# Rotary products finished on GpSimd, a head pair and a convolution moved later, and more filler matmuls in one router

**Trace summary.** One profiled execution on the slowest core, in us unless ns is written; L12 is line 12 of the kernel. 1 busy time (PEld: TensorE's weight loads), 2 busy tenths in 40 slices (PEclk: granted clock), 3 DMA queues, 4 the chain that ended last, 5 costly groups with the idle time before them and its releaser, 6 DMA issues.

```text
span 1310.1 us, 19372 instructions
## 1 busy us (share of the span) xinstructions
PE 1270.8 (97%) x7551; PEld 816.5 (62%) x7551; DVE 559.9 (43%) x1226; ACT 486.5 (37%) x1066; POOL 115.2 (9%) x167
## 2 busy tenths in 40 slices
PE   8999999999999999999999998999999999999996
PEld 7888588885787877454344433788877554344432
DVE  3325213262676584342222215677485342222224
ACT  3346333472753245212223223663235312223232
POOL 0000000000014321000000000004322000000000
PEclk9999999999999999979999999999999999999999
DMA  9753162322521124749999999221132859999994
GB/s 367 148 178 113 48 267 97 129 100 76 215 97 67 65 98 170 310 169 375 420 421 421 422 415 399 105 100 67 65 129 99 341 216 395 419 421 421 422 421 177
DMA packets 48848, 307.40 MB, mean 235 GB/s; under 512 B 5897, under 2 KB 6409, under 8 KB 16752
## 3 DMA queue, kind: packets, MB, share of 16 engines
q1 hardware_dynamic: 43760, 288.61, 55.8%
q0 software_dynamic: 3200, 8.16, 2.8%
q10 hardware_dynamic: 1792, 9.31, 1.9%
HBM read 301.05 MB, written 8.59 MB: 236 GB/s over the span
## 4 chain that ended last, share of the span: by engine, by line
PE 80%; DVE 12%; ACT 5%; issue 2%; DMA 1%; ACTq 0%; DVEq 0%; SPq 0%
PE ps L1149 22%; PE ps L1838 17%; PE ps L1865 9%; PE ps L1415 4%; PE ps L1189 4%; PE ps L1907 2%; PE ps L1928 2%; PE ps L1117 2%; PE ps L1157 1%; DVE projT L2790 1%; PE ps L1647 1%; DVE small L2789 1%; PE ps L1847 1%; DVE projT L2781 1%; PE ps L1538 1%
## 5 line engine op out<-in xcount | busy, mean ns | idle before, releaser
L1149 PE MATMUL ps<-hT,ring 128*128 128x272 f32 (+1 forms) x1776 | 420.3, 390 | 0.6 <-ACT hT L2025 0.6
L1149 PEld LDWEIGHTS ps<-hT,ring 128*128 128x128 f32 x1776 | 330.3, 190 | 62.7 <-issue 6.6
L1838 PE MATMUL ps<-ring,arena 128*64 128x512 f32 x416 | 139.0, 599 | 0.0
L3155 DVE TENSOR_TENSOR xo<-ps,xo 128x512 fp32r<-128x512 f32 x64 | 42.9, 689 | 100.6 <-ACT xo L2463 100.5
L3276 POOL TENSOR_TENSOR arena<-projT,cst 32x272 f32<-32x272 f32 x104 | 71.5, 687 | 115.8 <-DVE projT L2768 102.7
L1838 PE MATMUL ps<-projT,arena 128*64 128x512 f32 x240 | 80.0, 597 | 0.7 <-issue 0.7
L3146 DVE TENSOR_TENSOR arena<-arena,ps 128x256 f32<-128x256 f32 x32 | 13.5, 421 | 141.7 <-ACT arena L2450 141.2
L1838 PEld LDWEIGHTS ps<-ring,arena 128*64 128x64 f32 x416 | 40.2, 137 | 51.9 <-issue 51.1
L2448 ACT ACTIVATE arena<-ps 128x256 f32<-128x256 f32 x32 | 12.3, 383 | 138.4 <-PE ps L1838 138.4
L1415 PE MATMUL ps<-ring,projT 128*128 128x512 f32 x128 | 56.6, 596 | 0.0
L1189 PE MATMUL ps<-ring,arena 128*128 128x512 f32 x128 | 55.9, 593 | 0.0
(11 more groups left out here) (518 smaller groups left out, 2052.2 us busy)
## 6 DMA issues: line engine op xcount, KB each, us to landing
ring<-experts SPq DMA_DIRECT2D x72, 1024.0 KB, 17.3
ring<-w_in SPq DMA_DIRECT2D x62, 1024.0 KB, 5.1
projT<-experts SPq DMA_DIRECT2D x48, 1024.0 KB, 16.3
arena<-experts SPq DMA_DIRECT2D x22, 1024.0 KB, 12.4
prm<-experts SPq DMA_DIRECT2D x22, 1024.0 KB, 17.1
ring<-w_out SPq DMA_DIRECT2D x16, 1024.0 KB, 4.8
spare<-experts SPq DMA_DIRECT2D x12, 1024.0 KB, 15.0
lent<-experts SPq DMA_DIRECT2D x8, 1024.0 KB, 10.5
```

What stands on the lines that cost most here:

```text
L1149: mm = pe.matmul(ps[:, chunk_bank(blk, l, j), 0:ncols], w[:, j % 2, k, :], hT[:, k, T - ncols:T], start=(k == 0), stop=(k == KC - 1))
L1838: mm = pe.matmul(ps[64 * e:64 * e + 64, 0, :], xg[:, 4 * h + k, i % 2, 64 * e:64 * e + 64], w[e][:, k // 2, 512 * (k % 2):512 * (k % 2) + ...
L3155: v.tensor_tensor(low, ps[:, 4 + half, :], high, ALU.subtract).then_inc(s("pair_rows_copied"), 1)
```

**Starting point.**

| what | us |
|---|---|
| median of 3 runs (lowest, highest) | 1309.22 (1308.89, 1309.73) |
| the profiled execution: its time, its span | 1311.87, 1310.1 |
| TensorE busy with matmuls | 1270.8 |
| VectorE busy | 559.9 |
| ScalarE busy | 486.5 |
| GpSimd busy | 115.2 |
| TensorE's waits for VectorE before the level products (L1637), both second-block layers | 3.1 |
| TensorE's waits for VectorE before the turned probabilities (L1538), both layers | 4.3 |

**Computes.**

```python
def second_block(x, meta_tokens, w_in, conv_w, ..., ln2_g, ln2_b):
    h = jnp.concatenate([meta, x], axis=1)
    for l in range(DEPTH):                       # DEPTH = 2
        proj = h @ w_in[l]
        dq, dk, dv, dz, db, da, sq, sk, sv, iq, ik, iw = jnp.split(proj, SPLIT_POINTS, axis=-1)
        o_dn = deltanet_group(dq, dk, dv, dz, db, da, conv_w[l], a_log[l], dt_bias[l], dn_norm_g[l])
        o_sa = dsa_group(sq, sk, sv, iq, ik, iw, cos, sin, cos_i, sin_i, k_top)
        mix = jnp.concatenate([o_dn, o_sa.astype(o_dn.dtype)], axis=-1) @ w_out[l]
        h = layer_norm(DEEPNORM_ALPHA * h + mix, ln1_g[l], ln1_b[l])
        ffn = hier_moe(h, w_grp[l], b_grp[l], w_rtr[l], b_rtr[l], w1[l], w3[l], w2[l])
        h = layer_norm(DEEPNORM_ALPHA * h + ffn, ln2_g[l], ln2_b[l])
    return h[:, N_META:]

def apply_rope(x, cos, sin):
    half = x.shape[-1] // 2
    rot = jnp.concatenate([-x[..., half:], x[..., :half]], -1)
    return (x * cos.reshape(shape) + rot * sin.reshape(shape)).astype(x.dtype)
```

**Change tried.** GpSimd now does the whole rotary step, `rope` (6 operations for a chunk), and VectorE none of it. Convolution 1 moves from gap 2 to gap 3. The turning of head pair 0 moves from the middle of chunk 27 to the gap after it, and its weighing from gap 27 to gap 28. In the last layer, 12 chunks whose meta columns nobody reads (index queries, head queries, the z gate) are made for 256 columns in place of 272. Layer 0's router gets the filler that only layer 1's had.

```diff
+TOKENS_ONLY = {*range(IQ, IQ + 4), *(AQ + 3 * c for c in range(HEAD_PAIRS)), *range(NZ, NZ + 4)}
...
-        if 0 <= j - 1 < 8:
+        if j == 3:
+            at(j, ("conv", 1))
+        if 0 <= j - 1 < 8 and j != 2:
             at(j, ("conv", j - 1))
...
-        if j in ROPE_CHUNKS:
-            at(j + 2, ("rope_added", ROPE_CHUNKS.index(j)))
...
     for i, j in enumerate(ROPE_CHUNKS):
-        at(j + 1, ("rope_swapped", i))
+        at(j + 1, ("rope", i))
...
     for c in range(1, HEAD_PAIRS + 1):
+        if c == 1:
+            at(26, ("a_scores", 1), ("a_exps", 1))
+            at(27, ("a_turn", 0), ("a_norm", 1))
+            at(28, ("a_weigh", 0))
+            continue
         at(24 + 2 * c, ("a_turn", c - 1), ("a_scores", c), ("a_exps", c))
         at(25 + 2 * c, ("a_weigh", c - 1), ("a_norm", c))
...
-HALFWAY = {("key_sum",), ("values_in", 0), ("outputs", 0), ("values_in", 2), ("outputs", 2), ("tokens", 1), ("tokens", 3), ("a_turn", 0)}
+HALFWAY = {("key_sum",), ("values_in", 0), ("outputs", 0), ("values_in", 2), ("outputs", 2), ("tokens", 1), ("tokens", 3)}
...
+        def first_column(l, j):
+            return META if l == LAYERS - 1 and j in TOKENS_ONLY else 0
...
-                        project_chunk(2, l, step[1], T, late)
+                        project_chunk(2, l, step[1], T - first_column(l, step[1]), late)
...
-                if l == LAYERS - 1:
-                    keep_busy(5, 448, 448)
+                keep_busy(5, 448, 448)
...
-                keep_busy(4, *([256] if l < LAYERS - 1 else [384, 512, 512, 384]))
+                keep_busy(4, 384, 512, 512, 384)
...
-                    elif kind == "rope_added":
-                        i = step[1]
-                        x = projT[:, ROPE_CHUNKS[i], :]
-                        v.wait_ge(s("pool_product_ready"), pool_made["rope_swapped", i])
-                        V(v.tensor_tensor(x, x, const("cos"), ALU.mult))
-                        V(v.tensor_tensor(x, x, rtmp, ALU.add), s("rope_ready"))
...
-                    if step[0] == "rope_swapped":
+                    if step[0] == "rope":
 
                         i = step[1]
-                        g.wait_ge(s("projection_copied"), copied_at(2, ROPE_CHUNKS[i]))
-                        g.wait_ge(s("rope_ready"), i)
+                        j = ROPE_CHUNKS[i]
+                        cs = slice(first_column(l, j), T)
+                        g.wait_ge(s("projection_copied"), copied_at(2, j))
                         for q in range(4):
                             to, of = slice(32 * q, 32 * q + 32), slice(32 * (q ^ 1), 32 * (q ^ 1) + 32)
-                            G(g.tensor_tensor(rtmp[to], projT[of, ROPE_CHUNKS[i], :], const("sin")[of], ALU.mult),
-                              s("pool_product_ready") if q == 3 else None)
+                            G(g.tensor_tensor(rtmp[to, cs], projT[of, j, cs], const("sin")[of, cs], ALU.mult))
+                        x = projT[:, j, cs]
+                        G(g.tensor_tensor(x, x, const("cos")[:, cs], ALU.mult))
+                        G(g.tensor_tensor(x, x, rtmp[:, cs], ALU.add), s("rope_ready"))
                         continue
```

More of the change, by code:

```diff
@@ L515, in program @@
                  "delta_scores_done", "decay_diffs_ready", "decay_exps_ready", "upper_ready",
-                 "lower_done", "lower_copied", "pool_product_ready", "level_p_done", "level_p_copied", "level_q_done",
+                 "lower_done", "lower_copied", "level_block_ready", "level_p_done", "level_p_copied", "level_q_done",
                  "level_qt_done", "inverse_ready", "inverse_t_ready", "key_state_done",
@@ L955, in program @@
         made_t = counted([step for step in order if step[0] != "level_q" or step != last_level(step[1])], ("lower", "level_q"))
-        pool_made = counted([step for step in order if step[0] != "level_p" or step[2] < masked_levels(step[1])],
-                            ("lower", "level_p", "rope_swapped"))
+        blocks_made = counted([step for step in order if step[0] != "level_p" or step[2] < masked_levels(step[1])],
+                            ("lower", "level_p"))
         p_made = counted(order, ("level_p",))
@@ L1623, in turn_of @@
                         if not (t and step[2] == levels(t) - 1):
-                            pe.wait_ge(s("pool_product_ready"), pool_made[("level_p", t, i - 1) if i else ("lower", t)])
+                            pe.wait_ge(s("level_block_ready"), blocks_made[("level_p", t, i - 1) if i else ("lower", t)])
                         pe.wait_ge(s("inverse_ready"), made[before])
@@ L2183, in _ @@
                             a.sem_inc(ring_used, 1)
-                        L(a.activation(projT[:, j, :], ps[:, chunk_bank(2, l, j), 0:T], ACT.Copy), s("projection_copied"))
+                        c0 = first_column(l, j)
+                        L(a.activation(projT[:, j, c0:T], ps[:, chunk_bank(2, l, j), 0:T - c0], ACT.Copy), s("projection_copied"))
                     elif kind == "key_sum":
@@ L3293, in _ @@
                     G(g.tensor_tensor(lS[t][0:n], lT[t][0:n], bc(levl[0:n, i, 0:min(n, HALF)], 4, 1), ALU.mult),
-                      s("pool_product_ready"))
+                      s("level_block_ready"))
                 if l < LAYERS - 1:
```

**Predicted.** The prediction took TensorE, busy for 97% of the span, to bound the kernel wherever the change acts. Its terms summed as -2.5 - 1 + 0.4 = -3.1 us, so 1306.1 us, range 1303.4 to 1309.0.

**Effect.** Change in run time: +0.59%.

The changed kernel took 1316.85 us (median of 6 runs, 1316.09 to 1319.13) against 1309.15 us before (6 runs, 1307.91 to 1311.65): 1.0059 times the time before, 95% interval 1.0042 to 1.0076. It is slower by 7.7 us, outside the range of the prediction.

The account below looks back on a forecast made before the run.

Parts of the forecast that it names:

- Narrower chunks in the last layer: Last layer: 12 chunks of 256 columns in place of 272 save 0.21 us each, 2.5 us in all.
- The later turning of pair 0: Head pair 0: the second turning waits about as long as the first did (1.80 us), so 0 gained.
- VectorE's relief and the later convolution: Elsewhere than pair 0's turning: they may take 1 us in all off small waits before the level products.
- The filler in layer 0's router: Layer 0's router: some 2.8 us of delay, about 3 us back if the clock holds; put at +0.4 us.
- GpSimd's room for two more operations: GpSimd: it has room for the two more operations; no size given.
- The strongest way to the other side: Router filler at lower clock loses some 5 us, GpSimd traffic slows VectorE 1 us per layer: 1312.7 us; slower by over 0.2%: 0.08.

**Why the prediction was wrong.**

The main cause of the slowdown is the order of ScalarE's steps at head pair 0. The change names pair 1's exponentials ahead of pair 0's turning, and ScalarE, which takes its steps in the list's order, reaches them before the copy of pair 0's turned probabilities. Those exponentials wait for VectorE's masking, which waits for that same turning. So the copy comes 6.4 us later than with the exponentials behind it (491.00 against 484.60 us in layer 0), and TensorE stands for 4.34 us at the weighing of pair 0 in each of the two layers, 0.63 us more at the next turning, and then runs for about 8 us in which the granted clock was partly at its lower level. The head pair's move alone, on the kernel before, took 1321.24 us against 1309.80; with it alone undone the changed kernel took 1304.98 us in place of 1316.85; with only the exponentials moved behind the turning, 1308.08 us. The Trainium skill, in "PSUM — Partial Sum Buffer", section "Engine vs sequencer instructions", says that the queues of ScalarE, VectorE and GpSimd are strictly first in, first out. The trace agrees, with ScalarE idle for 6.33 us while a copy that was ready at 484.5 us stood in its list.

Step by step:

- Narrower chunks in the last layer, -2.5 us: right. A chunk of the last layer took 3.72 us against 3.93 us for the same chunk of the layer before it, 12 x 0.21 = 2.5 us.
- The later turning of pair 0, 0 us: this is the step that failed. The prediction said that the second turning would wait about as long as the first did. It followed the chain over TensorE and VectorE (turning, masking, exponentials, scaling), but took the weighing between the turnings for free and didn't walk ScalarE's list. In the changed kernel the whole move cost 11.9 us by the medians, of which 8.8 us went with ScalarE's order alone. The chain itself was sized well: with the exponentials moved behind the turning, 7.2 us lay between the first turning's end and the second, as before, and the second waited 2.33 us, where 1.80 us had been at the first. But even so the late turning wasn't free: that kernel took 3.1 us more than the one with the pair put back, with waits of 2.33 and 2.25 us at the second turning in the two layers against 0.97 and 1.21 us at the first, and with a lower clock for some 4 us behind the wait, which the prediction had no term for.
- VectorE's relief and the later convolution, -1 us: the right sign, but 2.4 us came, and from elsewhere. The wait of 1.80 us before pair 0's turning fell to 0.97 us in layer 0, and from 1.81 to 1.21 us in layer 1, once the pair stood in its old place, and in each layer TensorE gained 0.5 us in the stretch of the convolution's move (by the traces; neither part was tried alone). The waits before the level products, where the prediction put the gain, did not shrink: 3.1 us before, 3.4 us after.
- The filler in layer 0's router, +0.4 us from some 2.8 us of delay and about 3 us back: the mechanism was right, the sign of the net stays open. In three traces with it and three without, it put off the gather (TensorE's picking of the tokens of the first pair of experts) by 2.2 to 2.5 us, the clock held, the gather fell from 3.75 to 1.95 us, and 2.6 to 2.7 us came back before the next pair. From the router's counting products to the gates' product it is 16.1 us with it, and 16.2 to 16.7 us without. The timed runs lean the other way (with the pair put back, 1303.16 us without the filler and 1304.98 us with it), but their intervals overlap.
- GpSimd's room for two more operations: right. It was busy for 38 us more, and no wait of TensorE's list names it.
- The strongest way to the other side, the filler at the lower clock and GpSimd's traffic slowing VectorE: named wrongly. The kernel did end slower, to which the prediction had given a chance of 0.08, but with the pair put back and both of these still in, it took 4.8 us less than the kernel before.

With the failed step taken out, the predicted 1306.1 us is 1.1 us from what the kernel with the pair put back took. Part of that nearness is luck: the gains that the traces show, 2.5 and 2.4 us, add up to 4.9 us against the 4.8 us measured, where the prediction had 2.5 and 1 us, and 0.4 us against them for the filler.

**What to carry to other kernels.**

Where one list of steps is walked by several in-order engines, moving a step on one engine moves it on all. For every step that moves, walk each engine's list from there: if a step that now comes earlier waits for the moved one, everything behind it on that engine is late as well. A gap that is opened in the densest engine can cost more than its length: behind the wait of 4.34 us the clock fell, and the next four pieces of TensorE's work (the weighing, the turning, the scores and a chunk) took 10.35 us, against 7.50 us with the pair put back.

**What was not expected of the hardware.**

- The clock fell behind a wait of 4.34 us (0.67, 0.50 and 0.70 granted in three windows of 3 us) and briefly behind one of 2.33 us (0.62 and 0.53 granted), but was 1.00 in the windows around waits of 1.80 us before and 0.97 us with the pair put back. In layer 0 of the changed kernel the turning, the scores and the chunk after the wait took 2.32, 1.76 and 4.32 us, against 1.29, 0.97 and 3.93 us with the pair put back.
- Two VectorE operations took longer beside GpSimd. In the changed kernel a small operation and the next one took 0.52 and 0.98 us while GpSimd ran (0.52 and 0.97 us with the pair put back); the kernel before had 0.17 and 0.50 us for the same two, with GpSimd idle. First the changed kernel, then VectorE's two rows of the kernel before:

```profile
476.01 2.14 POOL L3282 TENSOR_TENSOR arena<-projT,cst 32x272 f32<-32x272 f32 x3
...
477.66 0.52 DVE L2817 TENSOR_SCALAR small<-small 128x4 f32<-128x4 f32 x1
478.21 0.98 DVE L2772 SCALAR_TENSOR_TENSOR projT<-projT,few_now 128x272 f32<-128x272 f32 x1
...
478.23 0.67 POOL L3284 TENSOR_TENSOR projT<-projT,cst 128x272 f32<-128x272 f32 x1
...
478.98 0.84 POOL L3285 TENSOR_TENSOR projT<-projT,arena 128x272 f32<-128x272 f32 x1
```

```profile
479.38 0.17 DVE L2812 TENSOR_SCALAR small<-small 128x4 f32<-128x4 f32 x1
479.58 0.50 DVE L2761 SCALAR_TENSOR_TENSOR projT<-projT,few_now 128x272 f32<-128x272 f32 x1
```

  The small one ends at 478.18 us, right where GpSimd's group does (478.15 us). The Trainium skill, in "SBUF — State Buffer", section "SBUF: two separate sides", has VectorE and GpSimd share one pair of ports as an exclusive lock, for a VectorE operation in a 2-port mode, or one with two inputs in SBUF beside a GpSimd operation that reads SBUF. The larger operation, which has two inputs in SBUF and took 0.48 us more, agrees in that it was held up. The small one reads a single small tile; whether it ran in such a mode isn't shown, so why it was held up stays open.
